# MLP first product in fp32r triples: on the 256-column parts one matmul for the high weights times low and high tokens, and the vector engine adds the second half

### What does this kernel compute?

```python
h = rms_norm(x, g_mlp) * (1.0 + scale2) + shift2
ff = jnp.square(jax.nn.relu(h @ w_ff1)) @ w_ff2
return x + gate2 * ff
```

### What does the change do?

The low and high token parts are now halves of one tile (index 0 is low, 1 is high). For a 256-column part one matmul of 2 x 256 columns multiplies w_hi by both, filling a whole PSUM bank, and a second of 256 columns adds w_lo·v_hi to the upper half. ScalarE copies the lower half as before, and DVE adds the upper half to the stored tile: eight additions and one rectify-and-square of 256 columns for each job from 1 on, counted by a new semaphore that PE waits for before it adds to the same buffer again. The copy of P4 is split in two (rectified for the 512-column part, plain for the 256-column part). Job 0 and the second product keep their matmuls; tiles there are only placed as pairs, and one buffer for second-product weights and one for high inputs change places.

```diff
+        def three_apart(out, w_hi, w_lo, v, first, last):
+            pe.matmul(out.rearrange("p (h n) -> p h n", h=2), w_hi, v, start=first, stop=False, skip_group_check=True)
+            return pe.matmul(out[:, HI * QC:(HI + 1) * QC], w_lo, v[:, HI], start=False, stop=last,
+                             skip_group_check=True)
...
             elif i == P2:
                 after(pe, ff1_copy, 4 * q)
+                if q > 1:
+                    pe.wait_ge(ff1_added, added(q - 1, P4))
             elif i == P3:
                 after(pe, hid_step, NHID * (q - 1) + C12)
             else:
                 pe.wait_ge(ff1_copy, 4 * q + {P6: 1, P7: 2, P4: 3}[i])
+                if q:
+                    pe.wait_ge(ff1_added, added(q, {P6: P1, P7: P6, P4: P7}[i]))
...
-                    m = three_more(out, w1_hi[o % 4][:, w], w1_lo[o % 4][:, w], v_hi[:, kk], v_lo[:, kk],
-                                   i in (P1, P5, P2, P3) and kk == 0, kk == FT - 1)
+                    m = (three_apart if part else three_of)(
+                        out, w1_hi[o % 4][:, w], w1_lo[o % 4][:, w], pair[:, :, kk],
+                        i in (P1, P5, P2, P3) and kk == 0, kk == FT - 1)
...
+A_P5, SQ_P4 = 7, 8
+ADDED = (P1, P6, P5, P2, P7, A_P5, P3, P4, SQ_P4)
...
+        def add_low(q, i):
+            own = 2 * (q % 2)
+            buf = {P5: 1, A_P5: 1, P2: 2 - own, P3: 3}.get(i, own)
+            tile = {P1: S_B11, P2: S_B11, P7: S_B22, A_P5: S_B22, P4: S_B21}.get(i, S_T3)
+            part = hid_tile(tile, q)[:, CH:HTOK]
...
+            dve.tensor_tensor(part, ps[:, 2 * CH * buf + HTOK:2 * CH * (buf + 1)], part, ALU.add).then_inc(ff1_added, 1)
+
+        def relu_square(q):
+            t = hid[S_B21][:, CH:HTOK]
+            dve.wait_ge(ff1_added, added(q, P4))
+            dve.scalar_tensor_tensor(t, t, 0.0, t, ALU.max, ALU.mult).then_inc(ff1_added, 1)
...
         token_lo(P6, 1)
+        add_low(1, P1)
         hid_out(0, T1)
         hid_out(0, T3)
         token_lo(P2, 1)
         hid_out(0, T2)
         token_sum(3, 1)
+        add_low(1, P6)
+        add_low(1, P5)
         token_lo(P7, 1)
         token_lo(P3, 1)
         token_lo(P4, 1)
         hid_out(0, T4)
         for q in range(1, NJ):
-            for step in (U2, C11, B11):
-                hid_out(q, step)
+            for i in (P1, P6, P5):
+                if q > 1:
+                    add_low(q, i)
+            hid_out(q, U2)
+            add_low(q, P2)
+            hid_out(q, C11)
+            hid_out(q, B11)
             if q == NJ - 1:
                 hin_split_lo(0)
-            for step in (C22, B22, C12, B12, T1, T3, T2):
+            add_low(q, P7)
+            add_low(q, A_P5)
+            hid_out(q, C22)
+            hid_out(q, B22)
+            add_low(q, P3)
+            for step in (C12, B12, T1, T3, T2):
                 hid_out(q, step)
+            add_low(q, P4)
+            relu_square(q)
             if q == REST:
                 w1_add(q + 1, P7)
                 w1_add(q + 1, P3)
             hid_out(q, T4)
```

More of the change, by code:

```diff
@@ L56 @@
 NTILE = 3 * FT
+LO, HI = range(2)
 ORDER = (0, 2, 1)
@@ L201, in build_encoder @@
     mod_raw = place("mod_raw", [P, 2, 2048], F32, s0)
-    ab_hi = place("ab_hi", [P, 2, FT, P], F32R, s0)
-    ab_lo = place("ab_lo", [P, 2, FT, P], F32R, s0 + 4096)
+    ab = place("ab", [P, 2, 2, FT, P], F32R, s0)
     a_f32 = place("a_f32", [P, FT, P], F32, s0 + 8192)
@@ L295, in build_encoder @@
     h2_r = place("h2_r", [P, NCH, FT, CH], F32, A0 + 2 * HALF)
[L296 to L299, removed]
+    two_f = place("two_f", [P, 2, NCH, FT, CH], F32R, A0)
+    two_r = place("two_r", [P, 2, NCH, FT, CH], F32R, A0 + 2 * HALF)
     t1_at, t2_at, t12_at, t4_at = X0, X0 + 32768, X0 + 16384, W0 + 24576
-    t1_s, t1_lo, t1_hi = (place(n, [P, FT, CH], dt, t1_at + o) for n, dt, o in (
-        ("t1_s", F32, 0), ("t1_lo", F32R, 0), ("t1_hi", F32R, 8192)))
@@ L312, in token_operand, with token_sums @@
-    def token_operand(i, part):
+    t1_s, t2_s, t12_s, t4_s = (place(n, [P, FT, CH], F32, o) for n, o in (
+        ("t1_s", t1_at), ("t2_s", t2_at), ("t12_s", t12_at), ("t4_s", t4_at)))
+    t1_two, t2_two, t12_two, t4_two = (place(n, [P, 2, FT, CH], F32R, o) for n, o in (
+        ("t1_two", t1_at), ("t2_two", t2_at), ("t12_two", t12_at), ("t4_two", t4_at)))
+    t4b_s = place("t4b_s", [P, FT, QC], F32, t4_at + 16384)
+    t4b_two = place("t4b_two", [P, 2, FT, QC], F32R, t4_at + 16384)
+    def token_sums(i, part):
@@ L314, in token_operand @@
         if part == 0:
[L315 to L318, removed]
+            return (h2_f[:, 0], t1_s[:], t2_s[:], h2_r[:, 0], h2_f[:, 2], h2_r[:, 2], t4_s[:])[i]
         a, b = slice(0, QC), slice(QC, CH)
[L320 to L326, removed]
+        return (h2_f[:, 1, :, a], t12_s[:, :, a], t12_s[:, :, b], h2_r[:, 1, :, a], h2_f[:, 1, :, b],
+                h2_r[:, 1, :, b], t4b_s[:])[i]
@@ L328, in hi_count, with token_pair @@
+    def token_pair(i, part):
+        if part == 0:
+            return (two_f[:, :, 0], t1_two[:], t2_two[:], two_r[:, :, 0], two_f[:, :, 2], two_r[:, :, 2],
+                    t4_two[:])[i]
+        a, b = slice(0, QC), slice(QC, CH)
+        return (two_f[:, :, 1, :, a], t12_two[:, :, :, a], t12_two[:, :, :, b], two_r[:, :, 1, :, a],
+                two_f[:, :, 1, :, b], two_r[:, :, 1, :, b], t4b_two[:])[i]
     def hi_count(i, part):
@@ L352, in build_encoder @@
     w2_raw = [place(f"w2_raw{i}", [P, GF, CH], F32, A0 + o) for i, o in enumerate((
-        0, 16384, 40960, 65536, 8192, 122880))]
+        0, 16384, 40960, 65536, 8192))]
+    w2_raw.append(place("w2_raw5", [P, GF, CH], F32, hid_at))
     w2_hi = [place(f"w2_hi{i}", [P, GF, CH], F32R, A0 + o) for i, o in enumerate((24576, 32768))]
@@ L356, in build_encoder, with hin_pair, hin_part @@
     hin_at = (A0 + 98304, A0 + 73728, A0 + 110592)
+    hin_apart = (36864, 12288, 12288)
     hin = [place(f"hin{i}", [P, GF, HTOK], F32, o) for i, o in enumerate(hin_at)]
-    hin_lo = [place(f"hin_lo{i}", [P, GF, HTOK], F32R, o) for i, o in enumerate(hin_at)]
-    hin_hi = [place(f"hin_hi{i}", [P, GF, HTOK], F32R, o) for i, o in enumerate((
-        A0 + 131072, A0 + 86016, hid_at))]
+    hin_two = [place(f"hin_two{i}", [P, 2, n // 4], F32R, o) for i, (o, n) in enumerate(zip(hin_at, hin_apart))]
+    def hin_pair(i, t, o, size):
+        return hin_two[i][:, :, t * HTOK + o:t * HTOK + o + size]
+    def hin_part(i, part):
+        return hin_two[i][:, part, 0:GF * HTOK]
     x2 = place("x2", [P, KD, T], F32, W0)
@@ L441, in build_encoder @@
     op_hi = sem("op_hi")
-    op_lo = [sem(f"op_lo{i}") for i in range(7)]
+    op_lo = sem("op_lo")
     ld_w1 = [sem(f"ld_w1_{b}") for b in range(4)]
@@ L447, in build_encoder @@
     ff1_copy, ff1_sq = sem("ff1_copy"), sem("ff1_sq")
+    ff1_added = sem("ff1_added")
     hid_step = sem("hid_step")
@@ L470, in build_encoder, with added @@
     NLOAD = NCH * KD
+    def added(q, i):
+        return len(ADDED) * (q - 1) + ADDED.index(i) + 1
     NN = NCH
@@ L656, in store_hid @@
                 sp.wait_ge(ff1_sq, q + 1)
+                if q:
+                    sp.wait_ge(ff1_added, added(q, SQ_P4))
             sp.dma_start(hid_d[j, :, pair, c0:c1], hid_tile(j, q)[:, c0:c1]).then_inc(st_hid[j], 16)
@@ L679, in load_w2 @@
                 if m < RAWS:
-                    sp.wait_ge(ff1_mm, 7 * (NJ - 1) + (P1, P7, P7, P3, P7, P6)[m] + 1)
+                    sp.wait_ge(ff1_mm, 7 * (NJ - 1) + (P1, P7, P7, P3, P7, P4)[m] + 1)
                 else:
                     w2_freed(m - RAWS)
+                if m == RAWS - 1:
+                    for i in range(7):
+                        sp.wait_ge(st_hid[i], 16 * NJ)
                 if b < SUM1:
@@ L801, in three_more, with three_of @@
             return pe.matmul(out, w_hi, v_hi, start=False, stop=last, skip_group_check=True)
+        def three_of(out, w_hi, w_lo, v, first, last):
+            return three_more(out, w_hi, w_lo, v[:, HI], v[:, LO], first, last)
+        def three_apart(out, w_hi, w_lo, v, first, last):
+            pe.matmul(out.rearrange("p (h n) -> p h n", h=2), w_hi, v, start=first, stop=False, skip_group_check=True)
+            return pe.matmul(out[:, HI * QC:(HI + 1) * QC], w_lo, v[:, HI], start=False, stop=last,
+                             skip_group_check=True)
         def norm_sum(n):
@@ L969, in pq @@
                         o = (n + 2 * s * t) * P
-                        m = three(bank[PQ_BANKS[f][i]][:, o:o + P], fold_hi[f][:, t, cols], fold_lo[f][:, t, cols],
-                                  ab_hi[:, t, f, :], ab_lo[:, t, f, :], True, True)
+                        m = three_of(bank[PQ_BANKS[f][i]][:, o:o + P], fold_hi[f][:, t, cols],
+                                     fold_lo[f][:, t, cols], ab[:, :, t, f, :], True, True)
                 m.then_inc(pq_mm, 1)
@@ L1092, in ff1_product @@
                 pe.wait_ge(op_hi, hi_count(i, part))
-                pe.wait_ge(op_lo[i], part + 1)
```

(65 more changed lines are left out.)

13 lines of the change are left out of this document (2 added, 11 removed).

### What did one profiled run look like?

How to read it: one execution, slowest core, us unless ns; L and a number is a source line. 1 busy time by engine, 2 the same in 40 slices (tenths; PEclk the granted TensorE clock), 3 DMA queues, 4 the chain that set the end, 5 groups by cost and what they waited for, 6 DMA issues and landing times.

```text
span 1403.9 us, 18642 instructions
## 1 busy us (share of the span) xinstructions
PE 1382.1 (98%) x7652; PEld 1188.1 (85%) x7652; DVE 803.1 (57%) x761; ACT 588.1 (42%) x703; POOL 477.7 (34%) x269
## 2 busy tenths in 40 slices
PE   5999999999999999999999999999999999999998
PEld 3877778898888888888888888888888888888887
DVE  5967688785438974554334543353645334344584
ACT  5667888565325632333222232332222223323152
POOL 0002111145003765474554545531432222333131
PEclk9999999999999999999999999999999999999999
DMA  9444411116210343334433343489997444445552
GB/s 370 167 158 157 158 61 38 46 31 222 109 60 31 120 165 128 141 134 153 144 117 121 120 157 140 162 293 389 373 381 275 151 150 155 166 171 198 201 189 90
DMA packets 75701, 231.30 MB, mean 165 GB/s; under 512 B 5729, under 2 KB 9953, under 8 KB 66786
## 3 DMA queue, kind: packets, MB, share of 16 engines
q1 hardware_dynamic: 75074, 229.60, 44.4%
q10 hardware_dynamic: 544, 0.52, 0.1%
HBM read 165.09 MB, written 65.01 MB: 164 GB/s over the span
## 4 chain that ended last, share of the span: by engine, by line
PE 95%; DVE 2%; DMA 1%; SPq 1%; issue 1%; ACT 0%; POOL 0%; DVEq 0%; ACTq 0%
PE bank L799 22%; PE bank L800 22%; PE bank L801 22%; PE bank L793 9%; PE bank L794 9%; PE bank L795 9%; DMA mod_first<-in_w_mod 1%; PE bank L828 1%; PE bank L840 0%; DVE lo_r L2152 0%; SPq L565 0%; DVE n_t L2124 0%; PE bank L810 0%; PE bank L818 0%; PE bank L849 0%
## 5 line engine op out<-in xcount | busy, mean ns | idle before, releaser
L799 PE MATMUL bank<-hin_hi,w_lo 128*128 128x512 f32 (+1 forms) x896 | 301.9, 337 | 0.0
L800 PE MATMUL bank<-hin_lo,w_hi 128*128 128x512 f32 (+1 forms) x896 | 301.4, 336 | 0.0
L801 PE MATMUL bank<-hin_hi,w_hi 128*128 128x512 f32 (+1 forms) x896 | 301.1, 336 | 0.0
L2529 POOL TENSOR_TENSOR w_lo<-w_raw,w_hi 128x2048 fp32r<-128x2048 f32 x28 | 134.7, 4812 | 321.8 <-ACT w_hi L1603 320.3
L2270 DVE TENSOR_TENSOR hin_lo<-hin,hin_hi 128x3072 fp32r<-128x3072 f32 x28 | 130.9, 4676 | 189.2 <-ACT hin_hi L1615 189.2
L799 PEld LDWEIGHTS bank<-hin_hi,w_lo 128*128 128x128 f32 x896 | 170.1, 190 | 18.1 <-issue 0.2
L800 PEld LDWEIGHTS bank<-hin_lo,w_hi 128*128 128x128 f32 x896 | 170.1, 190 | 17.6 <-issue 0.2
L801 PEld LDWEIGHTS bank<-hin_hi,w_hi 128*128 128x128 f32 x896 | 170.0, 190 | 17.8
L1603 ACT ACTIVATE w_hi<-w_raw 128x2048 fp32r<-128x2048 f32 x28 | 53.6, 1915 | 249.2 <-PE bank L801 178.4
L2521 POOL TENSOR_TENSOR w_lo<-w_raw,w_hi 128x512 fp32r<-128x512 f32 x43 | 65.3, 1519 | 183.9 <-ACT w_hi L1541 183.8
L1551 ACT ACTIVATE hid<-bank 128x768 f32<-128x768 f32 (+2 forms) x68 | 52.5, 772 | 162.8 <-PE bank L801 152.6
(11 more groups left out here) (293 smaller groups left out, 3170.5 us busy)
## 6 DMA issues: line engine op xcount, KB each, us to landing
hin<-hid_all SPq DMA_DIRECT2D x28, 1536.0 KB, 6.9
hid_all<-hid SPq DMA_DIRECT2D x105, 384.0 KB, 2.5
w_raw<-in_w_ff SPq DMA_DIRECT2D x36, 1024.0 KB, 9.2
mod_raw<-in_w_mod SPq DMA_DIRECT2D x16, 1024.0 KB, 6.5
w_raw<-in_w_ff SPq DMA_DIRECT2D x60, 256.0 KB, 3.4
x<-in_xT SPq DMA_DIRECT2D x5, 2048.0 KB, 14.5
w_sums<-w_raw SPq DMA_DIRECT2D x8, 1024.0 KB, 15.6
w_raw<-w_sums SPq DMA_DIRECT2D x8, 1024.0 KB, 9.8
```

The costliest lines, as they stand in the source:

```text
L799: pe.matmul(out, w_lo, v_hi, start=first, stop=False, skip_group_check=True)
L800: pe.matmul(out, w_hi, v_lo, start=False, stop=False, skip_group_check=True)
L801: return pe.matmul(out, w_hi, v_hi, start=False, stop=last, skip_group_check=True)
L2529: pool.tensor_tensor(w2_lo[n % 2][:].rearrange("p t n -> p (t n)"), w2_raw[m % RAWS][:].rearrange("p t n -> p (t n)"), w2_hi[n % 2][:].rea ...
```

### How fast was the old version?

| what | value |
|---|---|
| time, median of 3 | 1405.74 us (1405.68 to 1405.81) |
| span of the profiled execution | 1403.9 us |
| PE busy / DVE / ACT / POOL | 1382.1 / 803.1 / 588.1 / 477.7 us |
| chain that ended last, PE's share | 95% |
| PE idle before a matmul, 420 to 960 us | 0.4 us on DVE (once), 0.4 us on POOL (once) |
| window 506 to 535 us: PE, DVE busy | 29.00, 18.83 us |
| granted TensorE clock, windows from 380 to 1400 us | 1.00 |
| first product, 256-column triples | 448 (hi_f 128, hi_r 128, t 128, t4b 64) |
| DVE rectify-and-square of 256 columns, 550 to 1000 us | x3, mean 840 ns |

### Did it help?

Change in run time: +0.57%.

| | before | after |
|---|---|---|
| time, median | 1405.76 us (1405.68 to 1405.81, 4 runs) | 1414.93 us (1412.22 to 1415.92, 4 runs) |
| ratio of times | | 1.0057, 95% interval 1.0045 to 1.0069 |
| profiled execution: its time, its span | 1403.9 us span | 1412.22 us, 1410.0 us span |
| busy PE, DVE, ACT, POOL in the span | 1382.1, 803.1, 588.1, 477.7 us | 1380.4, 854.3, 585.9, 475.6 us |
| first product: start of P5 of job 0 to the first matmul of the second product | 467.5 us | 473.5 us |

The forecast was 1410.5 us, 1406 to 1414. The measured ratio puts the change at +8.0 us (1405.76 x 0.0057), which is 1413.8 us; the median itself lies 0.9 us above the range. The profiled execution ran with the granted clock at 1.000; the three others had 0.997 to 0.998 and took 2.4 to 3.7 us more, so the profile explains +6.1 us of span and not the whole median.

The account below looks back on a forecast made before the run. The prediction took TensorE to bound the first product: 1405.7 us, less 5.5 us for the matmul form, plus 10.4 us of waits on DVE, gave 1410.6 us. It forecast 1410.5 us, range 1406 to 1414.

Parts of the forecast that it names:

- its two terms: First product: 5.5 us saved by the new matmul form, against about 10.4 us of new PE waits on DVE.
- TensorE bounds the stage: First product: TensorE is busy throughout and idles 0.8 us in all, so gains or losses there reach the end.
- Ordinary jobs hide the additions: Ordinary jobs: DVE has room for eight additions of about 0.42 us and a square of about 0.84 us per job.
- The three tight places: Jobs 5 (with 6), 1 and 16: PE waits for additions in DVE's order, 4.6 (0.4 more, less 0.35), 4.4, 1.3 us.
- The term that was too large: First product, jobs 5, 6, 1 and 16: PE's waits for DVE's additions, about 10.4 us in sum.
- The gain of the matmul form: 256-column parts: a triple takes 0.347 us instead of 0.360; 448 times 0.0125 saves 5.5 us.
- The sum: Whole kernel: 1405.7 - 5.5 + 10.4 = 1410.6 us, slower by 0.35%.
- The rival: Three tight places: DVE's slowed operations regroup and absorb the waits, 5.5 us gain remains, 1400.2 us; chance of faster 0.10.

### Why was the prediction right on the direction, and where its two terms were off?

**Main cause.** The kernel became 0.57% slower (1405.76 to 1414.93 us, ratio 1.0057, interval 1.0045 to 1.0069) because TensorE, which is busy 98% of the time, now waits for VectorE's additions in five places of the first product, and the changed matmuls return little. The five waits cost 7.9 us from start to start, net of a 0.6 us wait of the kernel before. Two runs show them from both sides. With the additions and waits but the old matmuls, the MLP's first product (counted from P5 of job 0 to the first matmul of the second product) grew by 9.1 us, of which 7.7 were waits in the same five places; the kernel took 1416.5 us, ratio 1.0069 (1.0054 to 1.0084). With the old form kept in only four jobs (1, 5, 6 and 16), the full change fell to 1406.5 us, ratio 1.000 (0.999 to 1.0009).

**TensorE bounds the stage: right.** Both kernels have it busy for 98% of the span, and the waits reached the end: with 7.9 us more of them the span grew by 6.1 us, the rest being what the matmuls gave back.

**Ordinary jobs hide the additions: right.** With the old form in four jobs, 96 of the 128 additions stayed, in 12 jobs, and that kernel was even with the kernel before. One place was not foreseen, since it is hidden in the full change: with no waits in job 1, P6 of job 2 waits 1.0 us for its addition.

**The three tight places: right in mechanism, one wait missed, too large in size.** The prediction named waits of P6 of job 5 (with P6 of job 6 behind it), P4 of job 1 and P4 of job 16, each set by the end of VectorE's queue in the old trace plus the new operations. It gave 10.4 us in all; the trace shows 7.9. Job 1: 4.4 us forecast, all at P4; measured 3.1, and half of that (1.5) at P6, which the prediction did not name, so P4 itself waited only 1.6. Job 5: 4.6 forecast, 3.2 measured. Job 6: 0.4 forecast, 0.9 measured. Job 16: 1.3 and 1.3. Moving only the addition of P1 of job 5 ahead of the weight sums and T4 cut that wait from 2.99 to 0.74 us, so the order on VectorE is what made it.

The term that was too large used old durations for operations that had shifted in time. T4 of job 0 took 1.78 us before and 0.68 after; the first sum of weights for job 5 took 1.77 before and 0.68 after. That is 1.1 us in each of the two jobs, most of their 1.3 and 1.4 us of excess. The timelines of T4 of job 0 and of POOL beside it show why, before:

```profile
499.64 1.78 DVE L2237 TENSOR_TENSOR hid<-hid,hid 128x512 f32<-128x512 f32 x1
498.88 1.99 POOL L2521 TENSOR_TENSOR w_lo<-w_raw,w_hi 128x512 fp32r<-128x512 f32 x1 [0.25 <-ACT w_hi L1541]
```

and after:

```profile
499.46 0.68 DVE L2300 TENSOR_TENSOR hid<-hid,hid 128x512 f32<-128x512 f32 x1
500.08 1.30 POOL L2598 TENSOR_TENSOR w_lo<-w_raw,w_hi 128x512 fp32r<-128x512 f32 x1 [1.62 <-ACT w_hi L1572]
```

Before, a POOL operation was running when the subtraction started, and the subtraction ended 0.55 us after that operation's end (500.87). After, POOL's operation started only when the subtraction was nearly done. The first sum of weights met a POOL operation (594.12 to 596.08 us) in the old trace in the same way, and none in the new one. The rectify-and-square was put at 0.84 us and averages 0.55, but in job 4, where PE waits behind it, it took 1.06, so it does not explain the excess.

**The gain of the matmul form: wrong by a factor of almost four.** The prediction took 0.227 us for a 512-column matmul and 0.120 us for one of 256, each from a stretch of its own kind, and got 0.0125 us saved for each of 448 tiles, 5.5 us. The form alone, with no additions, gave 1.5 us (first product 467.5 to 466.0; ratio 0.9987, 0.9978 to 0.9997). In turns a wide matmul takes 0.235 us and a narrow one 0.117, and the following 512-column triples lose 0.004 us too. Neither the additions (with them the distances are the same) nor the two separated halves (with 512 contiguous columns it is 0.2347 us and again 466.0 us) are the reason. Taking turns is the larger part of it: with the four wide matmuls first and the four narrow ones behind them the first product took 463.7 us, 3.8 less than before, ratio 0.9968 (0.9957 to 0.9979). The order alone is thus worth 2.3 of the 4.0 us that were missing. Most of the other 1.7 us are in the same trace: the 512-column triples are still 0.0023 us slower than before, 1.0 us over 420 of them, the 256-column parts save 5.0 us and not 5.5, and the wait for POOL's weights in job 5 is 0.15 us longer. What the prediction lacked is that the rates of a stretch of one size do not hold where sizes change: a 512-column matmul behind a 256-column one takes 0.229 to 0.241 us in most of the first places, and 0.227 only later. Why TensorE does this is open.

The Trainium skill (TensorE: Matmul & The Clock Gate, section Back-to-back issue gap) gives the isolated distance of warm matmuls as N/2.4 + 2.5 ns. The traces differ: the 227 ns and 120 ns measured for 512 and 256 columns are N/2.4 + 14 and + 13 ns. An estimate from the Trainium skill's fixed part, 448 x 2.5 ns = 1.1 us, happens to be near the measured 1.5 us, but the 3.8 us of the run with grouped matmuls rule its fixed part out as the size of the saving.

**The sum.** The two errors had opposite effects: waits 2.5 us too high, gain 4.0 us too high. The forecast of +4.9 us stood against 7.9 - 1.5 = 6.4 by the parts and +6.0 us measured in the first product. That the sum came within 1.1 us of the measured one is partly luck, since its two terms were off by 2.5 and 4.0 us. The rival, that the tight places are absorbed and the 5.5 us remain (1400.2 us), failed: VectorE's slowed operations did regroup and gave back some 1.1 us in each of jobs 1 and 5, but 7.9 us of waits stayed.

**What the prediction left out: the clock.** The profiled execution of the changed kernel, at a granted clock of 1.000, took 1412.22 us; three others, at 0.997 to 0.998, took 1414.6 to 1415.9. Where these three lost it is not in a trace. With the old matmuls and the new waits one trace does show such a loss in the first product: behind the 2.9 us wait in job 5 the granted clock was 0.75 and 0.91 in the next two windows of 5 us, some 3.4 us at 1.2 GHz instead of 2.4, a loss of 1.7 us. The Trainium skill (TensorE: Matmul & The Clock Gate, section HAM oscillation — how this bites in real kernels) says that idle gaps of TensorE can bring the low clock back; that trace agrees with 0.75, and the trace of the full change, with 1.00 behind a 3.0 us wait, shows that it need not happen every time. The waits are not the only source. The traces of the form alone, of the contiguous columns and of the moved addition show 0.83 in the window from 25 to 35 us (1.7 us lost), in a stage that the change does not touch, and the kernel before also had executions at 0.998 beside the experiments (1407.0 to 1408.8 us, against 1405.7 at its fastest). How much of the last 2 us is due to the waits stays open.

### What carries over to other kernels?

When a change lets the bounding engine wait on a helper engine, don't compare busy shares: at each new wait, look at what stands ahead of the awaited operation in the helper's program order, above all at the first and last rounds and at rounds of another size. Average room (DVE was busy 54% of 700 to 900 us with the additions) hid them in ordinary jobs; waits in four jobs made the whole loss. And price a changed instruction stream in its own order, since two sizes in turns did not run at the rates that each has alone.

### What did the runs show of the hardware?

- Matmuls of 512 and 256 fp32r columns in turns: 0.235 us and 0.117 us from start to start, against 0.227 and 0.120 in stretches of one size. Whether the 512 columns were contiguous did not matter. A 512-column matmul behind a 256-column part settles at 0.227 us only after some places: from the sixth in the kernel before, the eleventh in turns, the tenth grouped.
- A DVE subtraction of two SBUF tiles that starts while a POOL operation runs ends a fixed time after that operation: 0.55 us for 512 columns, 0.81 us for 768. So T4 of job 0 took 1.78 us or 0.68, and 768 columns mostly took 1.93 us or 0.96. One that starts first is not slowed: T4 of job 4 took 0.95 us, though a POOL operation started 0.1 us after it. In the first product (457 to 935 us) this holds for every one of these subtractions, and the change moved many of them: 2 of 60 of 768 columns were slow before, 14 of 60 after.
- A wait of 2.9 us on TensorE was followed once by 3.4 us at the lower clock (1.2 GHz), and a wait of 3.0 us in another kernel was not.
